# Layer 1: row-tiled scores, bulk loads and stores issued by GpSimd, and a tile's query projections ahead of its gates in neighbouring blocks

## The edit

The order of the fills changes: blocks 0 and 1 of a tile now hold k and the 8 query projections of the next one, blocks 2 and 3 hold v and its 8 gate projections, and tile 0's 8 gates all come ahead of the first scores. Scores: Kbd becomes Kt, without the zeros; each matmul contracts 64 partitions against 256 columns, and a step is four of them, in turn from partitions 0 to 63 and 64 to 127, into two banks. The two key heads now lie in 64 partitions each, so K's rotation works on 128 partitions in place of 32, with four exchange transfers in place of two and constant rows set once, and ScalarE copies K once where it made two masked copies. Reads of PSUM follow the new layout. GpSimd issues the loads of y (one of 1 MB per tile in place of four), of h from block 5 on and the stores of the output but the last; the load of qT becomes two transfers.

```diff
--- before.py
+++ after.py
...
     order = [("k", -1, 0), ("v", -1, 0)] + [("q", 0, j) for j in range(6)] + [("k", 0, 0)]
-    order += [("q", 0, j) for j in range(6, 8)] + [("v", 0, 0)] + [("z", 0, c) for c in range(4)]
+    order += [("q", 0, j) for j in range(6, 8)] + [("v", 0, 0)] + [("z", 0, c) for c in range(8)]
 
     def fills(n):
 
-        t = n // 4 + 1
-        if n % 2:
-            t, c = ((n + 1) // 4, 0) if n % 4 == 3 else (n // 4, 4)
-            steps = [("z", t, c + k) for k in range(4)]
-        else:
-            steps = [("v", t, 0)] if n % 4 else [("k", t, 0)]
-            steps += [("q", t, 2 * (n % 4) + j) for j in range(4)]
-        return steps if t < NT1 else []
+        t, part = n // 4 + 1, n % 4
+        if t >= NT1:
+            return []
+        if part < 2:
+            return [("k", t, 0)] * (part == 0) + [("q", t, 4 * part + j) for j in range(4)]
+        return [("v", t, 0)] * (part == 2) + [("z", t, 4 * (part - 2) + j) for j in range(4)]
 
     for n in range(NB1 + 1):
         b, c, d = n - 1, n - 2, n - 3
-        fill = fills(n)
-        if n % 2:
+        fill = fills(n)[-4:]
+        if n % 4 >= 2:
 
             period = [("sv", n, 0), ("pt", b, 0), ("op", d, 1), ("sv", n, 1), ("fill", 0, 0), ("pt", b, 1), ("fill", 0, 0),
                       ("fa", c, 0), ("fill", 0, 0), ("fill", 0, 0), ("sv", n, 2), ("op", c, 0), ("sv", n, 3)]
-            period += fills(n + 1)[:1]
         else:
             period = [("sv", n, 0), ("pt", b, 0), ("op", d, 1), ("sv", n, 1), ("fill", 0, 0), ("fill", 0, 0), ("fa", c, 0),
                       ("sv", n, 2), ("pt", b, 1), ("fill", 0, 0), ("sv", n, 3), ("op", c, 0), ("fill", 0, 0)]
-            if n == 0:
-                period.insert(0, ("fill", 0, 0))
-            else:
-                fill = fill[1:]
-            if n == NB1:
-                period = [("sv", n, 0), ("pt", b, 0), ("op", d, 1), ("sv", n, 1), ("fa", c, 0), ("sv", n, 2), ("pt", b, 1),
-                          ("sv", n, 3), ("sv", n + 1, 0), ("op", c, 0), ("sv", n + 1, 1), ("op", c, 1), ("fa", b, 0),
-                          ("op", b, 0), ("op", b, 1)]
+        if n == 0:
+            period.insert(0, ("k", 1, 0))
+        if n == NB1:
+            period = [("sv", n, 0), ("pt", b, 0), ("op", d, 1), ("sv", n, 1), ("fa", c, 0), ("sv", n, 2), ("pt", b, 1),
+                      ("sv", n, 3), ("sv", n + 1, 0), ("op", c, 0), ("sv", n + 1, 1), ("op", c, 1), ("fa", b, 0),
+                      ("op", b, 0), ("op", b, 1)]
+        if n % 2:
+
+            period += [step for step in fills(n + 1)[:1] if step[0] in "kv"]
...
     "op": [("DVE", "rs", 0.1), ("ACT", "fs", 1.2), ("POOL", "fr", 3.2), ("ACT", "fn", 8.0), ("POOL", "ff", 9.5),
-           ("SP", "st", 12.5), ("SP", "hl", 20.5)],
+           ("POOL", "st", 9.6), ("POOL", "hl", 20.5)],
...
-                orders["SP"].append((now, no, ("yl", i // 4 + 2, 0)))
+                orders["POOL"].append((now, no, ("yl", i // 4 + 2, 0)))
...
+        if (what, i) == ("k", 0):
+            orders["POOL"].append((now + 0.9, no, ("yl", 1, 0)))
         for eng, name, lag in AFTER[what]:
+            if i == NB1 - 1 and name == "st":
+                eng = "SP"
...
-    tk = sbuf(a1, "tk", [32, 2, 512], F32)
+    tk = sbuf(a1, "tk", [128, 2, 512], F32)
+    XP = sbuf(a1, "XP", [128, 512], F32)
...
-    Kbd = sbuf(a1, "Kbd", [128, 2, 5, 2, 128], BF16)
-    XP = sbuf(a1, "XP", [32, 512], F32)
+    Kt = sbuf(a1, "Kt", [128, 2, 5, 128], BF16)
...
-                for x in range(2):
-                    e.dma_start(out=XP[16 * x:16 * x + 16, 0:n], in_=Kc[16 - 16 * x:32 - 16 * x, 0:n]).then_inc(
-                        *sig["xk%d" % x].inc(i))
-                if i == 0:
-                    e.wait_ge(*mm.of(("vl", -1)))
-                    load_yL(1)
+                for x in range(4):
+                    lo = 64 * (x // 2)
+                    e.dma_start(out=XP[lo + 8 * (x % 2):lo + 8 * (x % 2) + 8, 0:n],
+                                in_=Kc[lo + 8 - 8 * (x % 2):lo + 16 - 8 * (x % 2), 0:n]).then_inc(*sig["xk%d" % x].inc(i))
...
-                    if i == 0:
-                        e.dma_start(out=qT[:, 0, :, 0:128], in_=q_d[0, :, :, 0:128]).then_inc(*sig["qr0"].inc(0))
-                        e.dma_start(out=qT[:, 0, :, 128:512], in_=q_d[0, :, :, 128:512]).then_inc(*sig["qr2"].inc(0))
-                    else:
-                        e.dma_start(out=qT[:, i % 2, :, :], in_=q_d[i % 2]).then_inc(*sig["qr%d" % (i % 2)].inc(i))
+                    for c, nc_, name in ((0, 4, "qr0"), (4, 4, "qr2")) if i == 0 else ((0, 8, "qr%d" % (i % 2)),):
+                        for kv in range(2):
+                            src = custom_ap(q_d[i % 2, 8 * kv, c], [[16 * 4096, 8], [4096, 8], [1, 512 * nc_]])
+                            dst = qT[64 * kv:64 * kv + 64, i % 2, c:c + nc_, :].rearrange("p c t -> p (c t)")
+                            e.dma_start(out=dst, in_=src).then_inc(*sig[name].inc((i, kv)))
...
                 pr = (4 * i + j) % 2
                 b = claim([2 * pr, 2 * pr + 1], ("sc", i, j), ("pexp", (i, j)))
                 for c2 in range(2):
-                    r = e.matmul(out=ps[:, b + c2, :], lhsT=qT[:, t % 2, 2 * j + c2, 128 * st:128 * st + 128],
-                                 rhs=Kbd[:, t % 2, st:st + 2, :, :].rearrange("p a b t -> p (a b t)"), start=True, stop=True)
+                    for kv in range(2):
+                        half = slice(64 * kv, 64 * kv + 64)
+                        r = e.matmul(out=ps[:, b + kv, 256 * c2:256 * c2 + 256],
+                                     lhsT=qT[half, t % 2, 2 * j + c2, 128 * st:128 * st + 128],
+                                     rhs=Kt[half, t % 2, st:st + 2, :].rearrange("p a t -> p (a t)"), start=True, stop=True)
                 r.then_inc(*mm.inc(("sc", i, j)))
...
-                for kv in range(2):
-                    dst = Kbd[:, 0, 0:1, kv, :] if i < 0 else Kbd[:, i % 2, 1:5, kv, :]
-                    act(dst, Kc[:, 0:128 * nb].rearrange("p (b t) -> p b t", b=nb), AF.Copy, scale=col(C_KV + kv)).then_inc(
-                        *sig["kad"].inc(i if kv else (i, "half")))
+                dst = Kt[:, 0, 0:1, :] if i < 0 else Kt[:, i % 2, 1:5, :]
+                e.copy(out=dst, in_=Kc[:, 0:128 * nb].rearrange("p (b t) -> p b t", b=nb)).then_inc(*sig["kad"].inc(i))
...
-                    pair = ps[:, b:b + 2, :].rearrange("p c (a k t) -> p c a k t", a=2, k=2)
-                    old, new = pair[:, :, 0, :, :], pair[:, :, 1, :, :]
+                    pair = ps[:, b:b + 2, :].rearrange("p k (c a t) -> p k c a t", c=2, a=2)
+                    old, new = pair[:, :, :, 0, :], pair[:, :, :, 1, :]
...
+                if (i, b) == last_unit:
+                    e.wait_ge(*mm.of(("z",) + last_unit))
+                    e.memset(tk[:, 0, :], 1.0).then_inc(*sig["tkz"].inc(0))
+                    e.memset(tk[:, 1, :], 0.0).then_inc(*sig["tkz"].inc(1))
+                    e.memset(XP[:], 0.0).then_inc(*sig["tkz"].inc(2))
...
+        def load_yL(i):
+            for st in (2, 3):
+                e.wait_ge(*sig["ys%d" % ((1 + st) % 2)].of(4 * i + 1 + st))
+            e.dma_start(out=yL[:, i % 2, :, :, :].rearrange("p s k t -> p s (k t)"),
+                        in_=y1_d[4 * i + 1:4 * i + 5].rearrange("s p n -> p s n")).then_inc(*sig["pyl%d" % (i % 2)].inc(i))
...
-                kr = Kc[0:32, 0:n]
+                kr = Kc[:, 0:n]
                 e.tensor_tensor(out=kr, in0=kr, in1=tk[:, 0, 0:n], op=ALU.mult).then_inc(*sig["ka"].inc(i))
                 e.wait_ge(*sig["tk1"].of((i, 1)))
                 e.tensor_tensor(out=XP[:, 0:n], in0=XP[:, 0:n], in1=tk[:, 1, 0:n], op=ALU.mult).then_inc(*sig["kb"].inc(i))
...
+            if what == "yl" and i < NT1:
+                e.wait_ge(*(mm.of(("zl", i - 2, 7)) if i >= 2 else mm.of(("vl", -1))))
+                load_yL(i)
+            if what == "hl" and i + 5 < NB1:
+                n = i + 5
+                e.wait_ge(*sig["po%d" % (i % 2)].of(i))
+                e.wait_ge(*sig["hb%d" % ((n + 1) % 8)].of(n + 1))
+                e.dma_start(out=h1[:, n % 5, :], in_=h1_d[128 * n:128 * n + 128, :]).then_inc(
+                    *sig["px%d" % (n % 5)].inc(n))
+            if what == "st":
+                e.wait_ge(*sig["fin"].of(i))
+                e.dma_start(out=out_d[128 * i:128 * i + 128, :], in_=h1[:, i % 5, :]).then_inc(
+                    *sig["po%d" % (i % 2)].inc(i))
```

More of the change, by code:

```diff
@@ L51 @@
 C_MHALF = 67
-C_KV = 68
-NCST = 70
+NCST = 68
 R_BOUT = 0
@@ L95 @@
     "gz", "resid", "init1", "neg", "cmb", "mx", "nm", "vdf", "den", "rcp", "nrm", "gate", "finV", "rt", "vd",
-    "idf", "mtri", "rs0", "rs", "uhead", "utail", "wtail", "chead", "ctail", "bmul", "ka", "kb", "kr", "kcy", "qad",
+    "idf", "mtri", "tkz", "rs0", "rs", "uhead", "utail", "wtail", "chead", "ctail", "bmul", "ka", "kb", "kr", "kcy", "qad",
     "dm", "pu", "fin",
@@ L102 @@
```

(87 more changed lines are left out.)

## The computation

```python
# layer 0: h = x + even_mixer(rms_norm(x, g0))    (pooling and gated convolution, a SiLU gate, an output projection)
# layer 1:
y = rms_norm(h, g1)
q, k, v, z = split(y @ w_in + b_in)               # 16 query heads, 2 key heads, 2 value heads, each 64 wide; z is 1024 wide
q, k = partial_rotary(q), partial_rotary(k)       # the first 16 of a head's 64 dimensions
scores = einsum("bnqkgd,bnskd->bnkgqs", q, k_and_previous_block) / 8       # blocks of 128 queries, window 128
m = maximum(max(where(mask, scores, -inf)), sink)
p = exp(scores - m) / (sum(exp(scores - m)) + exp(sink - m))
h = h + (einsum("bnkgqs,bnskd->bnqkgd", p, v) * silu(z)) @ w_out + b_out
return rms_norm(h, final_g)
```

## Baseline

| | us |
|---|---|
| time, median of 3 runs | 1535.08 (1530.79 to 1539.87) |
| the profiled execution's own time | 1533.16 |
| its span, slowest core (core 2) | 1531.4 |
| spans of the eight cores | 1510.6 to 1531.4 |
| PE busy | 1434.8 (94%) |
| DVE, ACT, POOL busy | 858.7, 703.1, 499.1 |

### Its profile

The page is one execution under the profiler, slowest core; times in us unless marked ns, Lnnn a source line. Parts: engine busy times, 40 slices in busy tenths (PEclk is TensorE's granted clock), DMA queues, the critical chain, the costliest instruction groups (busy, mean ns, idle before and its releaser), DMA issues.

```text
span 1531.4 us, 29743 instructions; the slowest of 8 cores (1510.6 to 1531.4 us)
## 1 busy us (share of the span) xinstructions
PE 1434.8 (94%) x8400; PEld 719.1 (47%) x8400; DVE 858.7 (56%) x1605; ACT 703.1 (46%) x1398; POOL 499.1 (33%) x879
## 2 busy tenths in 40 slices
PE   3999999999999999999999999879888999999984
PEld 2444444444444444645556444434444555554442
DVE  3445554554654653645545446335656777776775
ACT  4244343342442442433434332246665677677762
POOL 2321231231231331322323232132535445445334
PEclk9999999999999999999999999889998999999997
DMA  8995332431431331533332283267897667675542
GB/s 164 173 187 94 105 68 49 127 60 49 131 56 49 118 56 47 132 58 110 53 100 63 57 154 77 111 192 139 169 183 167 170 176 177 179 176 150 145 111 83
DMA packets 161575, 178.62 MB, mean 117 GB/s; under 512 B 115480, under 2 KB 125432, under 8 KB 157704
## 3 DMA queue, kind: packets, MB, share of 16 engines
q1 hardware_dynamic: 152776, 134.90, 34.0%
q0 software_dynamic: 8208, 41.42, 17.2%
q10 hardware_dynamic: 432, 0.41, 0.1%
HBM read 122.27 MB, written 67.78 MB: 124 GB/s over the span
## 4 chain that ended last, share of the span: by engine, by line
PE 79%; DVE 6%; issue 5%; ACT 4%; DMA 3%; POOL 2%; SPq 1%; DVEq 0%; ACTq 0%; POOLq 0%
PE ps L646 40%; PE ps L726 14%; PE ps L742 12%; PE ps L823 5%; PE ps L790 3%; PE ps L653 1%; ACT P L830 1%; ACT L830 1%; DMA XP<-Kc 1%; PE ps L807 1%; PE ps L809 1%; DVE SW L1068 1%; DMA PF<-P 1%; DVE ps L1166 1%; DVE SZ L973 1%
## 5 line engine op out<-in xcount | busy, mean ns | idle before, releaser
L646 PE MATMUL ps<-yT,we 128*128 128x512 bf16 (+1 forms) x3456 | 692.0, 362 | 0.0
L646 PEld LDWEIGHTS ps<-yT,we 128*128 128x128 bf16 x3456 | 337.6, 98 | 344.5 <-issue 4.3
L742 PE MATMUL ps<-yL,w 128*128 128x512 bf16 (+1 forms) x1096 | 254.3, 384 | 1.9 <-DVE y1s L970 1.5
L726 PE MATMUL ps<-wo,big 128*128 128x512 bf16 x1056 | 230.4, 379 | 5.0 <-DVE big L970 3.5
L830 ACT ACTIVATE P<-ps,nm 128x128 bf16<-128x128 f32 x512 | 144.8, 371 | 74.8 <-DVE nm L973 74.4
L970 DVE TENSOR_TENSOR h<-ps,h 128x512 f32<-128x512 f32 x130 | 89.3, 687 | 149.2 <-PE ps L726 136.5
L726 PEld LDWEIGHTS ps<-wo,big 128*128 128x128 bf16 x1056 | 102.9, 98 | 128.4 <-issue 7.6
L1311 POOL TENSOR_TENSOR big<-SW,SZ 128x512 bf16<-128x512 f32 (+1 forms) x72 | 94.8, 1317 | 208.5 <-DVE SW L970 208.5
L742 PEld LDWEIGHTS ps<-yL,w 128*128 128x128 bf16 x1096 | 104.8, 99 | 120.9 <-issue 11.6
L1068 DVE TENSOR_TENSOR_SCAN SW<-SU,wcar 128x512 f32<-128x512 f32 (+1 forms) x72 | 86.4, 1200 | 115.2 <-POOL SU L1294 94.4
L973 DVE SCALAR_TENSOR_TENSOR SZ<-SU,cstt,SZ 128x512 f32<-128x512 f32 (+1 forms) x144 | 101.8, 707 | 77.9 <-ACT SZ L830 66.1
(11 more groups left out here) (108 smaller groups left out, 1469.8 us busy)
## 6 DMA issues: line engine op xcount, KB each, us to landing
h<-x_ext SPq DMA_DIRECT2D x33, 512.0 KB, 5.1
h1d<-h SPq DMA_DIRECT2D x32, 512.0 KB, 2.9
h1d<-rowc POOLq DMA_DIRECT2D x32, 512.0 KB, 8.1
h<-h1d SPq DMA_DIRECT2D x32, 512.0 KB, 4.5
out<-h SPq DMA_DIRECT2D x32, 512.0 KB, 3.3
y1d<-y1s SPq DMA_DIRECT2D x33, 256.0 KB, 2.2
yL<-y1d SPq DMA_DIRECT2D x33, 256.0 KB, 5.0
we<-wB POOLq DMA_DIRECT2D x8, 1024.0 KB, 16.5
```

Source lines behind the costliest of these rows:

```text
L646: r = e.matmul(out=ps[:, b, 0:n], lhsT=wk[:, kc, :], rhs=src(kc), start=kc == 0, stop=kc == 7)
L726: r = e.matmul(out=ps[:, bk, :], lhsT=big[:, kc, 128 * st:128 * st + 128], rhs=wo[:, kc, 512 * nh:512 * nh + 512], start=o == 0, stop=o == 15)
L742: r = e.matmul(out=ps[:, b, 0:n], lhsT=wk[:, kc, :], rhs=src(kc), start=kc == 0, stop=kc == 7)
```

## Timing with the edit

The kernel now needs 5.8% more time.

The changed kernel took 1624.24 and 1625.52 us, against a median of 1535.52 us before: 1.058 times as long, interval 1.053 to 1.064. The profiled execution took 1625.52 us, its slowest core 1623.7 us.

The account below looks back on a forecast made before the run. TensorE was taken to bound layer 1 in full swing, with idle stretches and a lower clock in the early tiles. Scores 15 plus waits 12 less GpSimd 2 gave 25 us: 1510 us, from 1484 to 1542.

Parts of the forecast that it names:

- The order of the projections: Early tiles of layer 1: earlier queries, four more gates before the first scores and freed stores save 12 us, clock included.
- the wait for the queries: PE's 8.7 us of waits for qT: queries finished one block earlier should end most of them.
- GpSimd's transfers: GpSimd, busy 57.66 of 120 us, issues two more transfers per block and may wait for a store: 2 us back.
- The stores that left SyncE's queue: Waiting stores no longer hold up transposes in SyncE's queue, which should shorten some of the 17.4 us for P.
- The row-tiled scores: Score steps, late tiles: array halves side by side save 0.215 us a step, 27.5 us at most; 15 us taken.
- one emptied end and none: Per score step, about 0.16 us lost where the array empties: 7 us kept with one end, 27 with none.
- the slower case that I named: Array empties at both step ends, 13 us lost, GpSimd's waits eat the order's gain: 1548 us; slower by over 0.5%: 0.15.
- The reading of the limits: Layer 1, 1300 to 1420 us: TensorE bounds, busy 118.15 of 120 us, against VectorE 89.14 and ScalarE 87.63.

## Looking back

### Why the prediction was wrong

A gain of 25 us was forecast, 1510 us; the kernel lost 89 us, 1625 us. The main cause is that the transposes of the probabilities, on which all attention steps hang, came late, and TensorE went idle behind them: 17 of 64 landed more than 10 us after their issue, against 4 before, and with the two parts of the change that delay them put back 55 of the 89 us returned and 2 such transposes were left. The new order of the projections cost most of the rest, by another way. Each part was measured by putting it back.

- **The load of the queries was not priced at all.** Since each key head now needs its own 64 partitions, the load became two transfers whose source has 8 as its outermost dimension. 1 MB then took 11 to 19 us to land, against 5.3 to 6.9 before, and the first transpose issued behind it in SyncE's queue landed after 10 to 28 us, against 5 to 12 before. With one transfer of 128 partitions, at the price of twice as many writes, the changed kernel took 1590.0 us in place of 1625: 35 us, with the order the largest part. The Trainium skill, DMA: Bandwidth & Descriptors, section Why a DMA increments its semaphore by 16 and not by 1, states that a transfer runs on the largest number of engines, up to 16, that divides the outermost dimension of both sides. By that rule, an estimate, the changed load ran on 8 engines; the trace agrees: each of its transfers left 8 completion marks where the one load left 16, and the same bytes took about twice as long or more. Whether the transposes behind it were held in the queue or on the engines was not separated.
- **The order of the projections was forecast to save waits, and cost 21 to 34 us.** It did remove the wait for the queries, 8.7 us, and the start of layer 1 gained 1.7 us of TensorE's work (104.85 us of the 120 from 940 to 1060 us, against 103.14). But with the gates in two neighbouring blocks no projection is left between the last score step of the one and the first of the next, and that step waits for ScalarE's exponentials to free its banks, about 2 us a tile at best. Alone on the kernel before it made 1533.7 into 1554.9 us: TensorE waited 16.8 us more for exponentials and 8.1 us more for gates, while the transposes landed as before (median 4.0 us, against 4.5). Taken out of the full change it gave 1625 back to 1590.5. That one projection moved between these two steps would cure it was not tried.
- **GpSimd's transfers were priced at 2 us and cost 14 to 21.** With them back in SyncE's queue the changed kernel took 1610.9 us, and with the one load of the queries as well 1569.4 against 1590.0. The stores that left SyncE's queue were to shorten the waits for exponentials; these rose from 17.4 to 32.9 us. The step that failed was to count only GpSimd's time. In the kernel with one load of the queries, a 1 MB load of y issued at 1124 us took 19 us, the transpose beside it 17.0, and two issued just after it had landed 18.6 and 15.6; with the four loads of 256 KB, and the loads of h and the stores, back in SyncE's queue no transpose took over 11.2. Which of the three kinds of transfer matters most was not separated, and neither was GpSimd's own standing before its stores, 17.8 us in 29 waits of the changed kernel.
- **The row-tiled scores were forecast to save 15 us, and by the trace save 1.** The halves did work side by side, as forecast: 0.10 us less from score to value matmul. But the array pays at both ends: 0.09 us before the scores, and about 0.1 us behind them, within the 0.33 us. From the projection to the value matmul it is 2.16 us before and 2.15 after, and 0.01 us times 128 steps is 1.3 us. With the scores, the wider rotation of K and the doubled query writes alone the kernel took 1535.4 and 1544.4 us, beside 1531.6 to 1540.7. The 15 us stood between one emptied end and none; the slower case that I named had both, at 0.16 us each, and measured they are about 0.2 us together, just what the halves save. The Trainium skill, TensorEngine Tiling (Array Packing), Key Properties, states that a change of tiling mode drains TensorE; the trace agrees, with these 0.09 and 0.1 us. Beside the new order these three parts did cost: 1569.4 us against 1554.9 for the order alone. The transposes then stand in SyncE's queue longer before they are issued, 217 us in all against 91, most often behind query writes; that these are the cause was not tried.

The reading of the limits was right for the kernel before: TensorE bounded the late tiles, at 118 of 120 us. What was missed is that a kernel at that limit has little room on its other chains: where two late transposes stood on the chain, from 1288 to 1334 us, TensorE worked for 1.06 of the 10 us from 1300. The way to slower that I named, 1548 us, had the array's two ends and GpSimd's waits in it, and neither of the two largest parts.

### What to carry to other kernels

Price a transfer by the shape of its access pattern, not by its bytes: when a layout change splits a load, look at what its outermost dimension becomes, and at what is queued behind it. Price the change of mode with row tiling: for two pairs of 256 columns between full-array matmuls it took all that the halves saved. More matmuls in a row in one mode were not tried. When fills are regrouped, check each seam of the new order for two steps that share a buffer and now have nothing between them.

### What the runs showed of the hardware

Entering half-array mode behind full-array matmuls cost 0.09 us and leaving it about 0.1 us, at full granted clock. Two transfers with an outermost dimension of 8 took 11 to 19 us for the 1 MB that one of 128 partitions brought in 5.3 to 6.9, and the first transpose issued behind them landed after 10 to 28 us. Where TensorE went idle for longer the granted clock fell too, from 0.95 to 0.83 in the stretch from 1060 to 1180 us. Its longest wait, 19.0 us, ended at 1173.4 us; the clock stood at 0.50 by then, the lower of its two levels (1.2 and 2.4 GHz), and the eight matmuls behind it took 3.17 us in place of 1.73. So part of the loss is matmuls at that level; how much was not separated.
